# Experts in 64-place blocks with fp32 weights as loaded, on one Trainium2 core

### What does this kernel compute?

```python
def hier_moe(h, lp):                    # h: 1056 x 1024
    g_sel = argmax(h @ w_rg + b_rg)     # one of 4 groups
    top_v, top_i = top_k(e_logits[rows, g_sel], 2)      # two of the group's 8 experts
    gate = softmax(top_v) * g_prob
    expert = g_sel * 8 + top_i          # 2112 assignments to 32 experts
    ...                                 # sorted by expert, each padded to whole blocks
    def expert_block(a):
        xblk, e = a
        return (silu(xblk @ w_gate[e]) * (xblk @ w_up[e])) @ w_down[e]   # 1024x512, 1024x512, 512x1024
    ...
    return segment_sum(yb[dest] * w_s, tok_s)
```

### What was edited?

Blocks hold 64 places. The gather reads half rows: 128 half rows of 512 elements for 64 tokens, so that four transposes of 128x128 turn them. The weights are not split: each product is one fp32 matmul with 64 stationary columns, and two run side by side in intent, one writing PSUM partitions 0 to 63 (gate and up for the first 256 hidden units, or the first half of the down columns), one writing 64 to 127. Three SBUF slots hold the weights of three whole experts. The transposes of the next block's rows follow gate and up, and down of a block follows gate and up of the next one. All rounding and rest operations of the stage are gone. The attention and the last stage's arithmetic are unchanged.

```diff
-PIECE = GC // 4
+PIECE = GC // 2
+BT = 64
+PARTS = P // BT
+NBLK = NE + 2 * LIVE // BT
+DP = D // PARTS
+XCH = KD // PARTS
+HCH = 4 // PARTS
+WSLOTS = 3
+GU, XB, HB, YBK = 0, 2, 4, 5
...
+        STAGES = (((0, 0), (1, 0)), ((0, 1), (1, 1)), ((2, 0), (2, 1)))
...
+            def load_stage(e, slot, stage):
+                for n, q in STAGES[stage]:
+                    c = slice(PIECE * q, PIECE * q + PIECE)
+                    src = io["w_moe"][bass.ds(e, 1), n, :, c].rearrange("a p c -> (a p) c")
+                    sp.dma_start(we[slot][n][:, c], src).then_inc(s(f"we_in{slot}{stage}"), 16)
+            def load_expert(e, slot):
+                done = sp.value_load(last_blk[0:1, bass.ds(e - WSLOTS, 1)], min_val=0, max_val=NBLK - 2) + 1
+                sp.wait_ge(s("gu_mm"), done)
+                load_stage(e, slot, 0)
+                load_stage(e, slot, 1)
+                sp.wait_ge(s("y_mm"), done)
+                load_stage(e, slot, 2)
...
-            with sp.Fori(1, NE) as e:
-                b = sp.value_load(last_blk[0:1, bass.ds(e - 1, 1)], min_val=0, max_val=MAXBLK - 2) + 1
-                for n in range(3):
-                    for q in range(2):
-                        sp.wait_ge(s(f"w_used{n}"), 2 * b - 1 + q)
-                        load_piece(e, n, q)
+            with sp.Fori(1, NE // WSLOTS) as i:
+                for slot in range(WSLOTS):
+                    load_expert(i * WSLOTS + slot, slot)
...
             def turn_x(b):
                 pe.wait_ge(s("x_got"), 16 * b + 16)
+                for k in range(XCH):
+                    last = pe.transpose(ps[:, XB, P * k:P * k + P], xg[:, P * k:P * k + P], ident)
+                last.then_inc(s("x_tr"), 1)
...
+            def gate_up(b, slot, loaded, first):
+                pe.wait_ge(s("x_out"), b + 1)
+                if not first:
+                    pe.wait_ge(s("hid"), b)
                 for k in range(KD):
+                    if k % 4 == 0:
+                        pe.wait_ge(s(f"we_in{slot}{k // 4}"), 32 * loaded)
+                    if k == 5 and not first:
+                        turn_h(b - 1)
+                    for c in range(PARTS):
+                        last = pe.matmul(ps[rows_at(c), GU, :], xb[:, k % XCH, rows_at(k // XCH)],
+                                         we[slot][c][:, 2 * HH * k:2 * HH * k + 2 * HH], start=k == 0,
+                                         stop=k == KD - 1, skip_group_check=True)
+                last.then_inc(s("gu_mm"), 1)
                 turn_x(b + 1)
+            def down(b, slot, loaded):
+                pe.wait_ge(s("h_out"), b + 1)
+                pe.wait_ge(s("y_read"), b + 1)
+                pe.wait_ge(s(f"we_in{slot}2"), 32 * loaded)
                 for k in range(4):
+                    for c in range(PARTS):
+                        last = pe.matmul(ps[rows_at(c), YBK, 0:DP], hb[:, k % HCH, rows_at(k // HCH)],
+                                         we[slot][2][:, D * k + DP * c:D * k + DP * c + DP], start=k == 0, stop=k == 3,
+                                         skip_group_check=True)
+                last.then_inc(s("y_mm"), 1)
+            def expert(e, slot, loaded, before, had):
+                b = pe.value_load(last_blk[0:1, bass.ds(e - 1, 1)], min_val=0, max_val=NBLK - 2) + 1
+                gate_up(b, slot, loaded, False)
+                down(b - 1, before, had)
+                more_blocks(e, b, slot, loaded)
...
+            with act.Fori(1, nb) as b:
+                silu(b)
+                drain_y(b)
...
+            with dve.Fori(1, nb) as b:
+                drain_h(b - 1)
+                dve.wait_ge(s("gu_mm"), b + 1)
+                drain_x(b + 1)
+                hidden(b)
...
-            with pool.Fori(1, nb) as b:
+            fetch(3, False)
+            give(1)
+            with pool.Fori(2, nb) as b:
+                fetch(b + 2, False)
+                given(b - 1)
                 give(b)
-                fetch(b + 2, False)
-                given(b)
```

More of the change, by code:

```diff
@@ L189 @@
 HH = DE // 2
+BT = 64
+PARTS = P // BT
+EBLK = NTL * PARTS
+NBLK = NE + 2 * LIVE // BT
[4 more added lines that the diff above has]
+GU, XB, HB, YBK = 0, 2, 4, 5
 K_IDENT, K_NTRI, K_NONES, K_SUP, K_ONES, K_MASK, K_ROT = (P * n for n in range(7))
@@ L350, in build @@
         ms_hi[0], ms_lo[0] = (r.take(f"ms_{n}0", [P, KD, P], F32R) for n in ("hi", "lo"))
-        g2 = r.take("g2", [P, D])
-        b2 = r.take("b2", [P, D])
+        r = Region(work + 3 * 4 * GC + 1024)
+        wr_at = r.at
         wr = r.take("wr", [P, KD, NR])
@@ L368, in build @@
         erank = r.take("erank", [P, NTL, 2])
+        onehot_at = r.at
         onehot = r.take("onehot", [P, NTL, 2, NE])
@@ L383, in build @@
         blk = r.take("blk", [P, 4])
-        blk_i = r.take("blk_i", [1, 2, MAXBLK + 2], I32)
+        blk_i = r.take("blk_i", [1, 2, NBLK + 2], I32)
         last_blk = r.take("last_blk", [1, NE], I32)
@@ L387, in build @@
         spare = r.take("spare", [P, 1])
+        first_i = r.take("first_i", [P, 2], I32)
         scratch_end = r.at
[L390 to L406, removed]
+        third = 4 * GC
+        spots = [[work, work + third, base], [base + third, base + 2 * third, base + 3 * third],
+                 [work + 2 * third, moe_small, moe_small + third]]
+        tokens_at = moe_small + 2 * third
+        assert base + 4 * third <= nc_u
+        we = [[nc.alloc_sbuf_tensor_at(f"we{n}{k}", [P, GC], F32, offset=at) for k, at in enumerate(row)]
+              for n, row in enumerate(spots)]
+        r = Region(base + 4 * third)
+        xg = r.take("xg", [P, DP])
+        hid = r.take("hid", [P, DE // PARTS])
+        assert r.at <= moe_small - NTL * D * 4
+        r = Region(tokens_at)
+        tokens = r.take("tokens", [P, NE, EBLK], I32)
+        dest = r.take("dest", [P, NE, EBLK], I32)
+        xb = r.take("xb", [P, XCH, P])
+        assert r.at <= work
+        sg = nc.alloc_sbuf_tensor_at("sg", [P, DE // PARTS], F32, offset=work + 3 * third)
+        assert work + 3 * third + 4 * DE // PARTS <= wr_at
+        hb = nc.alloc_sbuf_tensor_at("hb", [P, HCH, P], F32, offset=wr_at)
+        yb = nc.alloc_sbuf_tensor_at("yb", [P, DP], F32, offset=onehot_at)
+        pad = nc.alloc_sbuf_tensor_at("pad", [P, NCOL], F32, offset=moe_small)
+        rank_i = nc.alloc_sbuf_tensor_at("rank_i", [P, NCOL], I32, offset=moe_small + 4 * NCOL)
+        g2, b2 = (nc.alloc_sbuf_tensor_at(n, [P, D], F32, offset=work + 2 * third + 4096 * k)
+                  for k, n in ((1, "g2"), (2, "b2")))
         sup_r, ones_r = (nc.alloc_sbuf_tensor_at(n, [P, P], F32R, offset=const_at + 4 * k)
@@ L551, in _ @@
             sp.wait_ge(s("ms_split"), NTL)
-            for q in range(2):
-                load_piece(0, 2, q)
+            load_stage(0, 0, 0)
+            load_stage(0, 0, 1)
             put_rows(NTL - 3)
             sp.wait_ge(s("o_mm"), NTL + 1)
-            for n in range(2):
-                for q in range(2):
-                    load_piece(0, n, q)
+            load_stage(0, 0, 2)
+            load_stage(1, 1, 0)
             put_rows(NTL - 2)
             put_rows(NTL - 1)
-            sp.wait_ge(s("plan"), 3)
-            with sp.Fori(1, NE) as e:
-                b = sp.value_load(last_blk[0:1, bass.ds(e - 1, 1)], min_val=0, max_val=MAXBLK - 2) + 1
-                for n in range(3):
-                    for q in range(2):
-                        sp.wait_ge(s(f"w_used{n}"), 2 * b - 1 + q)
-                        load_piece(e, n, q)
-            nb = sp.value_load(last_blk[0:1, NE - 1:NE], min_val=NE - 1, max_val=MAXBLK - 1) + 1
+            load_stage(1, 1, 1)
+            load_stage(1, 1, 2)
+            sp.wait_ge(s("tokens"), 2)
+            for stage in range(3):
+                load_stage(2, 2, stage)
+            sp.wait_ge(s("plan"), 3)
+            with sp.Fori(1, NE // WSLOTS) as i:
+                for slot in range(WSLOTS):
+                    load_expert(i * WSLOTS + slot, slot)
+            for e in range(NE // WSLOTS * WSLOTS, NE):
+                load_expert(e, e % WSLOTS)
+            done = sp.value_load(last_blk[0:1, NE - 3:NE - 2], min_val=0, max_val=NBLK - 2) + 1
+            sp.wait_ge(s("gu_mm"), done)
+            for dst, src in ((g2, "ln2_g"), (b2, "ln2_b")):
+                sp.dma_start(dst[:], io[src].partition_broadcast(P)).then_inc(s("ln2_in"), 16)
+            nb = sp.value_load(last_blk[0:1, NE - 1:NE], min_val=NE - 1, max_val=NBLK - 1) + 1
             sp.wait_ge(s("y_sent"), 16 * nb)
@@ L1063, in turn_x @@
                 pe.wait_ge(s("x_got"), 16 * b + 16)
-                for k in range(KD):
[L1065 to L1092, removed]
+                for k in range(XCH):
+                    last = pe.transpose(ps[:, XB, P * k:P * k + P], xg[:, P * k:P * k + P], ident)
@@ new lines, in turn_x, with turn_h, rows_at @@
+                last.then_inc(s("x_tr"), 1)
+            def turn_h(b):
+                pe.wait_ge(s("hid"), b + 1)
```

(225 more changed lines are left out.)

61 lines of the change are left out of this document (4 added, 57 removed).

### What did one profiled run look like?

One profiled execution on the slowest core, in us unless ns is written; L12 is line 12 of the kernel. 1 busy time (PEld: TensorE's weight loads), 2 busy tenths in 40 slices (PEclk: granted clock), 3 DMA queues, 4 the chain that ended last, 5 costly groups with the idle time before them and its releaser, 6 DMA issues.

```text
span 1641.4 us, 27765 instructions
## 1 busy us (share of the span) xinstructions
PE 1596.3 (97%) x9498; PEld 1371.9 (84%) x9499; DVE 1096.3 (67%) x1793; ACT 831.3 (51%) x1336; POOL 270.4 (16%) x398
## 2 busy tenths in 40 slices
PE   8989999899999999999978999999999999999998
PEld 8979999898999899998856888888888888888873
DVE  4556666465655546552788966559996658699977
ACT  3134444443444444111243855558885557688854
POOL 0000000000000000004432222223222223223221
PEclk9999999999999999999987999999999999999999
DMA  5320000411111115541255966679996667899967
GB/s 217 80 60 27 27 29 25 167 54 52 54 60 60 57 41 180 186 159 52 77 199 208 405 271 244 228 287 412 410 413 261 252 254 327 346 415 408 413 261 307
DMA packets 65433, 327.43 MB, mean 199 GB/s; under 512 B 8016, under 2 KB 14800, under 8 KB 38704
## 3 DMA queue, kind: packets, MB, share of 16 engines
q1 hardware_dynamic: 52592, 280.68, 44.6%
q0 software_dynamic: 11808, 43.00, 7.1%
q10 hardware_dynamic: 960, 2.75, 0.7%
HBM read 280.88 MB, written 42.76 MB: 197 GB/s over the span
## 4 chain that ended last, share of the span: by engine, by line
PE 92%; DVE 5%; DMA 1%; issue 1%; ACT 1%; SPq 0%; POOL 0%; DVEq 0%; ACTq 0%
PE ps L1088 9%; PE ps L1090 9%; PE ps L1089 9%; PE ps L1106 4%; PE ps L1104 4%; PE ps L1105 4%; PE ps L876 4%; PE ps L607 4%; PE ps L608 4%; PE ps L609 4%; PE ps L877 4%; PE ps L878 4%; PE ps L805 2%; PE ps L1065 2%; PE ps L769 2%; PE ps L929 2%
## 5 line engine op out<-in xcount | busy, mean ns | idle before, releaser
L1997 DVE TENSOR_TENSOR we_lo<-we_raw,we_hi 128x1024 fp32r<-128x1024 f32 x384 | 447.8, 1219 | 9.0 <-ACT we_hi L1451 6.8
L1451 ACT ACTIVATE we_hi<-we_raw 128x1024 fp32r<-128x1024 f32 x384 | 377.8, 1051 | 8.7 <-DMA we_raw<-w_moe 4.5
L1088 PE MATMUL ps<-we_hi,xb_hi 128*128 128x512 f32 x640 | 254.8, 398 | 1.4 <-DVE xb_lo L2077 1.3
L1090 PE MATMUL ps<-we_hi,xb_lo 128*128 128x512 f32 x640 | 251.6, 393 | 0.0
L1089 PE MATMUL ps<-we_lo,xb_hi 128*128 128x512 f32 x640 | 250.6, 392 | 0.0
L607 PE MATMUL ps<-xT_hi,win_hi 128*128 128x358 f32 (+1 forms) x432 | 145.5, 337 | 8.0 <-DVE win_lo L1574 8.0
L1088 PEld LDWEIGHTS ps<-we_hi,xb_hi 128*128 128x128 f32 x640 | 121.0, 189 | 26.6 <-DVE xb_lo L2077 1.7
L608 PE MATMUL ps<-xT_lo,win_hi 128*128 128x358 f32 (+1 forms) x432 | 142.7, 330 | 0.0
L1090 PEld LDWEIGHTS ps<-we_hi,xb_lo 128*128 128x128 f32 x640 | 120.7, 189 | 26.3
L609 PE MATMUL ps<-xT_hi,win_lo 128*128 128x358 f32 (+1 forms) x432 | 142.3, 329 | 0.0
L1089 PEld LDWEIGHTS ps<-we_lo,xb_hi 128*128 128x128 f32 x640 | 121.0, 189 | 25.0
(11 more groups left out here) (376 smaller groups left out, 3155.2 us busy)
## 6 DMA issues: line engine op xcount, KB each, us to landing
we_raw<-w_moe SPq DMA_DIRECT2D x192, 1024.0 KB, 7.2
win_raw<-w_u SPq DMA_DIRECT2D x18, 512.0 KB, 3.6
gates<-sgt SPq DMA_DIRECT2D x48, 176.0 KB, 1.8
back<-gates SPq DMA_DIRECT2D x8, 1056.0 KB, 5.9
wgate_raw<-w_mix SPq DMA_DIRECT2D x16, 512.0 KB, 3.6
yg<-y_rows SPq DMA_DIRECT2D x8, 1024.0 KB, 8.9
xT_raw<-xT SPq DMA_DIRECT2D x8, 536.0 KB, 8.1
kvb<-U SPq DMA_DIRECT2D x1, 4224.0 KB, 16.8
```

Source lines behind the costliest of these rows:

```text
L1088: pe.matmul(o, xb_hi[:, k, :], e_hi[half][:, c], start=k == 0, stop=False)
L1090: last = pe.matmul(o, xb_lo[:, k, :], e_hi[half][:, c], start=False, stop=k == KD - 1)
L1451: act.activation(e_hi[n][:, c], e_raw[n][:, c], ACT.Copy).then_inc(s("d_hi" if n == 2 else "e_hi"), 1)
L1997: dve.tensor_tensor(e_lo[n][:, c], e_raw[n][:, c], as_f32(e_hi[n][:, c]), ALU.subtract).then_inc(s("d_split" if n == 2 else "e_split"), 1)
```

### What were the times without the change?

| what | value |
|---|---|
| median of 3 runs | 1643.74 us (1642.59 to 1644.93) |
| span of the profiled execution | 1641.4 us |
| PE, PEld, DVE, ACT busy | 97%, 84%, 67%, 51% |
| chain that ended last | PE 92%, DVE 5%; L1088 to L1090 9% each, L1104 to L1106 4% each |
| first gate/up product of a pair of operands, L1088 | x640, 16 in a block, so 40 blocks |
| split of the weights: L1997 on DVE, L1451 on ACT | 447.8 us and 377.8 us busy |
| DMA | 327.43 MB, mean 199 GB/s; expert weights 192 transfers of 1,024 KB |
| gather of a block's rows, issue to landing, smallest/median/largest | 4.2/6.6/8.6 us |
| transposes of a block's rows, L1065 | 8 in 1.04 us |

### What happened to the run time?

The kernel now needs 3.6% less time.

| | before | after |
|---|---|---|
| median | 1643.16 us (4 runs) | 1583.24 us (4 runs, 1582.24 to 1585.37) |
| ratio to before | 1 | 0.9635, 95% interval 0.9621 to 0.9649 |
| span of the profiled execution | 1641.4 us | 1580.5 us |
| experts' stage, first to last matmul | 717.6 us | 653.5 us |
| blocks | 40 | 54 |

The kernel became 60 us faster. In the profiles the stage gave 64.1 us; ahead of it nothing moved by more than 1 us, and behind it 2.4 us were lost.

A forecast was written before the change was run, and what follows sets the result against it. TensorE was taken to bound the experts' stage: 875 us ahead, 616 for 54 blocks, 20 for weight waits and 45 behind sum to 1556 us, against 1641. Forecast 1558 us, 8 times in 10 between 1520 and 1612.

The forecast's parts named there:

- 54 blocks: Experts' stage: estimated 54 of 64 blocks (50 to 58), from DMA rates showing about half of the experts light; 616 us.
- That TensorE is the limit, not the splits: Experts' stage: TensorE bounds it, 722 us for 40 blocks with PE full; none of a new block's 11.4 us waits for splits.
- That the halves overlap at 512 columns: Experts' blocks: fp32 matmuls in two column halves overlap, as in the attention; 12 pairs of 0.86 us, 10.3 us a block.
- The rival in the forecast: Experts' blocks: 512-column halves don't overlap; 21.7 us a block, kernel 2090 us; no own chance, slower by over 0.2% 0.09.
- 11.4 us a block: Experts' stage: pairs 10.3 us, six transposes 0.7 us, changes between full and half width 0.4 us.
- 20 us for waits on weights: Experts' stage: left for waits where one-block experts need 16.5 us of loads against PE's 11.4.
- 45 us behind the stage: After the experts' stage: little change expected from 43 us; 45 us entered in the sum.
- Three buffers: Weight loads: running up to three experts ahead gives back most of 16.5 us of loads against PE's 11.4.

### Why was the prediction right, and where it was off?

**The main cause.** Two things together made the kernel faster: fp32 matmuls with 64 stationary columns run in pairs, one in each column half of TensorE, in the time of one; and blocks of 64 hold less padding. 40 blocks of 128 are 5,120 places, 54 blocks of 64 are 3,456. A block of 128 took 17.9 us, 0.140 us a place; a block of 64 takes 11.56 us, 0.181 us a place. So each place became dearer by 29%, and there are 32.5% fewer: 717 us of blocks became 624 us. Of those 93 us, 29 were given back inside the stage, most of it to waits for weights and the slower clock behind them. Each part alone is a loss. With fp32 weights in blocks of 128 the kernel took 1800 us, 156 us more than before. With blocks of 64 and the two halves one after the other, so that they overlap only where the half changes, it took 1850 us, at 16.9 us a block. Not run: the split fp32r products in blocks of 64, and the new order of transposes and down alone. TensorE waited only 1.4 us for the operands of gate and up in the whole stage before, so the new order had next to no waits to remove.

**That TensorE is the limit, not the splits: right.** VectorE and ScalarE lost 471 and 456 us of work for 61 us of time, and the kernel of before without splits was no faster.

**That the halves overlap at 512 columns: right, carried over from 128 columns.** It was read from the attention, where fp32 matmuls of 128 columns in alternating halves followed each other at half the interval. At 512 columns two records, one of each half, take 0.43 us, the price of one. The rival in the forecast, 2090 us if they did not, failed; with the order of the halves changed the interval inside one half was 0.43 us a record.

**54 blocks: right, and the exact hit is partly luck.** The trace had 40 blocks of 128 and DMA rates that told experts with one block from those with two, which gave an estimate of 50 to 58. 1728 records of gate and up at 32 a block make 54. Each block more or less would have moved the time by 11.56 us, so an estimate two off would have missed by another 23 us.

**The terms that were off.** The sum was 1556 us and the forecast 1558, against a median of 1583 and a span of 1580.5. Three small terms were all too low, by 24 us together:

- 11.4 us a block became 11.56: transposes and changes of width took 1.3 us, not 1.1. Over 54 blocks that is 8 to 9 us.
- 20 us for waits on weights became 29 us for all that the stage takes beyond full pace. The forecast counted the waits alone. With half of the weight bytes left out, the waits (16.0 us) vanished and the kernel was 25 us faster. At three of the ten waits the granted clock fell from 2.4 to 1.2 GHz, for 13.6 us in all by the clock of the slices; behind the longest, twelve records took 4.6 us instead of 2.8.
- 45 us behind the stage became 51. The forecast took the stage's end of the kernel before at 1597.7 us, a row in the middle of the last stage's matmuls, which begin at 1592.65. From 1597.7 us 43.7 us were left, from 1592.65 us 48.8, and after the change 51.1. Of the 2.4 us by which that part grew, 2.3 lie behind the last matmul: GpSimd's closing DRAIN, which ends 0.2 us ahead of the span in both kernels, took 10.1 us instead of 7.8. Why it did stays open.

**Three buffers: right in direction.** The forecast said that loads running ahead give most of the difference between 16.5 us of loads and 11.4 us of TensorE back. How large a share they give back was not measured, but with the lead cut to two experts the kernel took 1622 us, 38 us more: without the third buffer more than half of the gain is gone.

### What carries over to other kernels?

Count TensorE's cost per useful row: three fp32r passes at full width beat one fp32 product at full width, but where more than half of the places are padding, as here with 2,112 rows in 5,120 places, two fp32 products side by side in column halves beat them. A block of 64 cost 11.56 us against 17.9 for one of 128, so the smaller block pays while it needs less than 1.55 times as many blocks; here it was 54 to 40, 1.35. Issue the two halves alternately; the same matmuls sorted by half cost 46% more a block. When a stage turns from compute-bound to load-bound in stretches, price the lead of the buffers, and more for the waits than their own length: here 16.0 us of waits cost 25 us, in part because the clock fell at three of ten. No rule for which wait lowers it came out: it fell at one of 2.03 us, and with two buffers it stayed at 2.4 GHz through one of 3.03 us.

### What was not expected?

With the matmuls of each group sorted by half, a block took 16.87 us, and records of the next group in the other half appear between the last records of the group before. The first record of the next gate and up starts at 1063.40 us; three records of the down before it start only at 1063.83, 1064.25 and 1064.68 us, although they stand earlier in the program. So TensorE overlaps about four records across a change of half. By the Trainium skill, "TensorE: Matmul & The Clock Gate", part 3, matmuls start and end strictly in program order; the records of this run differ, and the measurement decides. The page's other statement there, that matmuls in different tiles of the array run concurrently, agrees with the 0.43 us for a pair of records.

The Trainium skill, "TensorEngine Tiling (Array Packing)", Key Properties, says that a change of tiling mode drains TensorE. The trace does not contradict it and does not show it either: a block needs 1.3 us beside its pairs for six transposes at full width and the changes to and from half width, and how much of that is draining was not measured.
